# A hybrid attention and delta-rule block: the level products of the triangular inverse move 64 columns instead of 128

## The chip, the cores and the metric

The kernel runs on the 8 cores of one Trainium2 chip. Each core computes 64 of the 512 rows of the output by itself; no core talks to another. The metric is the device time of the slowest core in microseconds (us), the median of several runs.

## What is computed

One layer on 512 frames of width 1024, with 16 meta tokens ahead: LayerNorm, a projection into many parts, sliding-window attention with sinks beside a gated delta rule with 8 heads, a merge by gates, an output projection, LayerNorm, a SwiGLU feed-forward and a last LayerNorm. The part that matters here is the delta rule. For each chunk of positions and each head the reference solves a unit lower triangular system:

```python
lmat = jnp.where(strict, jnp.einsum('bhnid,bhnjd->bhnij', kb, kc) * decay, 0.0)
amat = lmat + jnp.eye(CHUNK, dtype=jnp.float32)
rhs = jnp.concatenate([vc * bc[..., None], kb * jnp.exp(g)[..., None]], axis=-1)
sol = lax.linalg.triangular_solve(amat, rhs, left_side=True, lower=True, unit_diagonal=True)
...
v_new = u_i - jnp.einsum('bhcd,bhde->bhce', w_i, s)
o = jnp.einsum('bhcd,bhde->bhce', q_i, s) + jnp.einsum('bhij,bhje->bhie', a_i, v_new)
s = s * gl[..., None, None] + jnp.einsum('bhcd,bhce->bhde', k_i, v_new)
```

## The kernel before

**Chunks.** The kernel works the delta rule in chunk 0 (the 16 meta tokens, in squares of 32) and chunks 1 to 4 of 128 positions. The 8 heads go in two groups g of 4, and every stage of `delta` is done for g = 0 and then for g = 1: four matmuls on TensorE, one per head, into one bank of PSUM, and then VectorE or ScalarE reads the bank of all four heads at once.

**The inverse.** Instead of solving, the kernel builds the inverse of the 128x128 triangle by doubling blocks. At level l the inverse is known in diagonal blocks of size 2^l (tile `X`, its transpose in `XT`), and the block below each pair is filled: stage `y` multiplies the triangle (`U`) by `X`, and VectorE takes of the product the columns of the even blocks, times a mask, into `Y` (L1467, 64 columns per head); stage `z` multiplies `XT` by `Y`, VectorE subtracts the result from the even blocks of `X` (L1477) and transposes it into `XT` (L1533, L1537). Levels 1 to 5 have 128x128 weights; level 6, the last one, is a product of 64x64 already. All products are float32. In the trace each float32 matmul appears as two records of MATMUL and two of LDWEIGHTS, so one stage of one group is 8 records of each.

**The order.** TensorE's order is fixed by a list (`plan`, L190): the stages of the two groups alternate, and between them stand steps of other work by shares (`BEHIND`): in chunks 1 and 2 one step of the column projections at a time (L796, two float32r matmuls with 256 moving columns), in chunks 3 and 4 blocks of 512-column products with 64x128 weights (L826, 8 records in a run). `y` of level 1 waits for the first transposed inverse (`X`, L1450), which ends a chain of four VectorE operations (L1445, L1448, L1449, L1450) per group. `y` of a later level waits for `z` of the level before, `z` waits for `y` and for the transpose.

**Weights and DMA.** SyncE streams weights in blocks of 512 KB into slots that become free as the program goes on. From L826's later groups on (after the delta rule) TensorE works down these blocks to the end.

The matmuls stand in the table at L953 to L969, all issued by L970; L1464 and L1467 are VectorE's side. In `y`, `square` is the whole product of 128 columns in PSUM and `left` its first 64 columns.

Of the kernel before, what the change touches and what calls it, by code (L numbers as in the profile page):

```python
# [110 lines left out]
def levels_of(n):  # L111

    return (P if n else META).bit_length() - 1


def rows_of(stage, n):

    return 1 << levels_of(n) if stage[0] in "yz" and int(stage[1:]) == levels_of(n) - 1 else chunk_of(n)[1]


def turns_before(n):

    return sum(levels_of(m) - 1 for m in range(n))
# [218 lines left out]
def build(nc, xseq, meta, wstream, consts, cols, rows, short, out):  # L342
    with ExitStack() as ctx:
# [62 lines left out]
        y = keep("y", [P, KT, OWN])  # L406
# [51 lines left out]
        U = at_work("U", [P, 2, 4, P])  # L458
        XT = at_work("XT", [P, 2, 4, P])
        X = at_work("X", [P, 2, 4, P])  # L460
        Y = at_work("Y", [P, 2, 4, P])
# [109 lines left out]
        def wait_free(eng, *key):  # L571

            bank, before = use[key]
            if before:
                eng.wait_ge(taken[bank], before)
# [6 lines left out]
        def wait_taken(eng, *key):  # L582
            bank, before = use[key]
            eng.wait_ge(taken[bank], before + 1)
# [30 lines left out]
        def kv_heads(n, first, head):  # L615

            return kv_rest[:, n - 1, first + head, :] if n else kv_meta[:, first + head, :]

        def heads(t, g, c, w):
            return t[:c, g, :, :w]  # L620

        def bank4(key, c, w):
            return ps[:c, use[key][0], :].rearrange("p (h t) -> p h t", h=4)[:, :, :w]
# [62 lines left out]
        def col_target(b):  # L686
            j = b - B_AKV
            return (akT, avT)[j // 2][:, j % 2, :] if b < B_GQ else q_cols[:, b - B_GQ, :]

        def unit(a):  # L690

            return divmod(a, 2)
# [68 lines left out]
        def _(pe):  # L761
# [135 lines left out]
            def delta(stage_, n, g):  # L897
                c = rows_of(stage_, n)
                key = (stage_, n, g)
                bank = use[key][0]  # L900
                last = levels_of(n) - 1
                if stage_ in "kv" and n == 0:
                    pe.wait_ge(silu_done, GH if stage_ == "k" else NKV)
                wait_free(pe, *key)
                kind, level = stage_[0], int(stage_[1:] or 0)
                if kind == "d":
                    pe.wait_ge(tri_ready, 2 * n + g + 1)
                    nc.tensor.matmul(bank4(key, c, c), cst[:c, C_GT, :c], heads(tri_la, g, c, c),  # L908
                                     start=True, stop=True).then_inc(filled[bank], 1)
                    return  # L910
                if kind == "q":
                    pe.wait_ge(q_ready, 1)
                elif kind == "y":
                    if level == 1:
                        pe.wait_ge(inverse_turned[g], turns_before(n) + 1)
                    else:
                        wait_taken(pe, f"z{level - 1}", n, g)
                elif kind == "z":
                    wait_taken(pe, f"y{level}", n, g)
                    pe.wait_ge(inverse_turned[g], turns_before(n) + level)  # L920
                elif kind in "sr":
                    wait_taken(pe, "t", n - 1, g)
                elif kind == "p":
                    wait_taken(pe, f"z{last}", n, g)
                    if n:
                        pe.wait_ge(r_ready[g], n)
                    else:
                        pe.wait_ge(vtok_ready[g], 1)
                elif kind == "o":
                    wait_taken(pe, "p", n, g)  # L930
                    wait_taken(pe, "w", n, g)
                elif kind == "t":
                    pe.wait_ge(kdec_ready[g], n + 1)
                    wait_taken(pe, "p", n, g)
                elif kind == "f":
                    pe.wait_ge(o_ready[g], 1)
                for j in range(4):
                    head = 4 * g + j
                    wide = ps[:c, bank, j * P:(j + 1) * P]
                    square = ps[:c, bank, j * P:j * P + c]  # L940
                    h2 = c // 2
                    left = square[:, 0:h2]
                    half_rows = slice(h2 if c == P else 0, c)
                    full = ps[:, bank, j * P:(j + 1) * P]
                    queries = full[OROWS]
                    if kind in "kv":
                        mm = nc.tensor.transpose(wide, kv_heads(n, GH * (kind == "v"), head), ident)  # L947
                    elif kind == "q":
                        mm = nc.tensor.matmul(queries, q_own[:, head, :], ident, start=True, stop=True)
                    elif kind == "f":  # L950
                        mm = nc.tensor.transpose(full[:, 0:OWN], oraw[OROWS, g, j, :], ident[OROWS, OROWS])
                    else:
                        dst, lhs, rhs = {  # L953
                            "g": lambda: (square, kv_heads(n, 0, head), kv_heads(n, 0, head)),
                            "w": lambda: (full[:, 0:OWN], kv_heads(n, 0, head), q_own[:, head, :]),


                            "y": lambda: (square, U[:c, g, j, :c], X[:c, g, j, :c])
                                 if level < LEVELS - 1 else
                                 (left[h2:c], U[:h2, g, j, h2:c], X[:h2, g, j, :h2]),  # L960
                            "z": lambda: (square.rearrange("p (i t) -> p i t", i=2), XT[:c, g, j, :c],
                                          Y[:c, g, j, :h2].unsqueeze(1).to_broadcast([c, 2, h2])) if level < last else
                                 (left[:h2], Y[half_rows, g, j, :h2], XT[half_rows, g, j, h2:c]),
                            "s": lambda: (wide, kv_heads(n, 0, head), state[:, head, :]),
                            "p": lambda: (wide, XT[:c, g, j, :c], vtok[:c, g, j, :]),
                            "r": lambda: (queries, q_own[:, head, :], state[:, head, :]),
                            "o": lambda: (queries, AT[:, g, j, :], vnew[:, g, j, :]),
                            "t": lambda: (full, ktok[n % 2][:c, g, j, :], vnew[:c, g, j, :]),
                        }[kind]()  # L969
                        mm = nc.tensor.matmul(dst, lhs, rhs, start=True, stop=True)  # L970
                mm.then_inc(filled[bank], 1)
# [10 lines left out]
            def scores(a):  # L982
                pr, e = unit(a)
                if a == 0:
                    wait_taken(pe, "col", B_AKV + 1)
                    wait_taken(pe, "fold", GROUP_AT["aq", 0])
                wait_free(pe, "scores", a)
                part = slice(DH * e, DH * (e + 1))
                for ip in range(2):
                    q = aqT[part, 4 * pr + 2 * ip:4 * pr + 2 * ip + 2, :].rearrange("p i t -> p (i t)")  # L990
                    mm = nc.tensor.matmul(ps[:, 3, ip * WKEYS:(ip + 1) * WKEYS], q, akT[part, pr, :],
                                          start=(ip == 0), stop=(ip == 1), skip_group_check=True)
                mm.then_inc(filled[3], 1)
# [43 lines left out]
            for what, *at in steps:  # L1037
# [24 lines left out]
                elif what == "att":  # L1062
                    a, s = at
# [211 lines left out]
        def _(dve):  # L1275
# [142 lines left out]
            def delta(stage_, n, g):  # L1418
                c = rows_of(stage_, n)
                key = (stage_, n, g)  # L1420
# [39 lines left out]
                elif kind == "y" and int(stage_[1:]) < LEVELS - 1:  # L1460
                    wait_filled(dve, *key)
                    level = int(stage_[1:])
                    blocks = lambda t: t.rearrange("p h (b s) -> p h b s", s=1 << level)
                    src = bank4(key, c, c).rearrange("p h (b two s) -> p h b two s", two=2, s=1 << level)[:, :, :, 0]  # L1464
                    at = P // 2 * ((level - 1) % 2)
                    pairs = cst[:c, C_LEVEL + (level - 1) // 2, at:at + c // 2].unsqueeze(1)
                    take(tt(blocks(heads(Y, g, c, c // 2)), src, blocks(pairs.to_broadcast([c, 4, c // 2])), ALU.mult), *key)  # L1467
                elif kind == "z":
                    wait_filled(dve, *key)
                    level, h2 = int(stage_[1:]), c // 2  # L1470
# [38 lines left out]
                elif kind == "t":  # L1509
                    s = state[:, hs, :]  # L1510
# [324 lines left out]
```

## Time and profile before

| | |
|---|---|
| median of 3 runs | 530.6 us (529.18 to 534.33) |
| the profiled execution, its own time | 525.61 us |
| spans of its 8 cores | 517.8 to 523.4 us, core 7 the longest |
| mean granted TensorE clock of its cores | 0.938 (core 7) to 0.949 (core 5) |
| TensorE busy with matmuls / weight loads (core 3) | 457.0 us (87%) / 343.5 us (66%) |
| VectorE, ScalarE, GpSimd busy | 300.0, 124.7, 47.6 us |
| HBM read | 83.68 MB, 161 GB/s over the span |

PE is TensorE's matmuls, PEld its weight loads, DVE VectorE, ACT ScalarE, POOL GpSimd. PEclk is the granted share of TensorE's full clock: 1.00 is 2.4 GHz and 0.50 is 1.2 GHz. The page shows core 3 (span 523.0 us); the answers of the trace are of core 7 (523.4 us) where nothing else is said. In a row of stretches the first number after the times is the length, and x counts the records that touch the stretch.

### The profile page before, as it was taken

What the parts mean: (1) busy time and instruction counts of PE and PEld (TensorE: products, weight loads), DVE (VectorE), ACT (ScalarE), POOL (GpSimd) and SP (SyncE); (2) the same over time, 40 slices, a digit from 0 to 9 for tenths busy, and PEclk for the clock granted to TensorE, in tenths of its full rate; (3) what the DMA queues carried; (4) which work ended last, traced back from release to release, by engine and by line L of the source; (5) the groups of instructions that cost most, each with busy time, mean ns of one, the idle gap of its engine ahead of it and who ended that gap; (6) DMA issues with size and microseconds to landing.
All of it is one profiled execution on the core that took longest, in us unless ns stands there. A gap on an engine that the chain in (4) does not pass through costs nothing.

```text
span 523.0 us, 7691 instructions; the slowest of 8 cores (517.8 to 523.4 us)
## 1 busy us (share of the span) xinstructions
PE 457.0 (87%) x3057; PEld 343.5 (66%) x3057; DVE 300.0 (57%) x542; ACT 124.7 (24%) x229; POOL 47.6 (9%) x48
## 2 busy tenths in 40 slices
PE   5388999999997979888997998868997898999994
PEld 1388999989996878878983885635875433433431
DVE  4995656796566677697779564665664622100002
ACT  2305745453243510130030001422111100111100
POOL 1000000030000500050039000300000100000000
PEclk9999979999997889999999798999998988989997
DMA  7941412312132111151059992858322999999970
GB/s 228 273 147 49 133 41 86 115 42 82 41 103 100 40 40 42 38 159 47 2 158 274 331 344 101 266 148 247 105 81 76 290 324 343 318 317 351 332 242 20
DMA packets 24308, 84.69 MB, mean 162 GB/s; under 512 B 2817, under 2 KB 3201, under 8 KB 24273
## 3 DMA queue, kind: packets, MB, share of 16 engines
q1 hardware_dynamic: 24274, 84.21, 51.0%
q8 instruction: 24, 0.39, 0.3%
q14 instruction: 10, 0.08, 0.1%
HBM read 83.68 MB, written 0.26 MB: 161 GB/s over the span
## 4 chain that ended last, share of the span: by engine, by line
PE 58%; DVE 18%; issue 17%; ACT 4%; DMA 1%; POOL 0%; SPq 0%; POOLq 0%; DVEq 0%; ACTq 0%
PE ps L970 22%; PE ps L769 18%; PE ps L826 8%; PE ps L796 3%; PE ps L947 2%; DVE XT L1449 1%; DMA xin<-in_xseq 1%; PE ps L908 1%; DVE XT L1448 1%; DVE state L1512 1%; DVE dec L1459 1%; DVE st L1294 1%; DVE X L1450 1%; DVE low_wst L1357 1%; DVE U L1445 1%
## 5 line engine op out<-in xcount | busy, mean ns | idle before, releaser
L769 PE MATMUL ps<-hT,whi 128*128 128x264 f32 x544 | 108.1, 299 | 5.8 <-DVE hT L1368 3.6
L769 PEld LDWEIGHTS ps<-hT,whi 128*128 128x128 f32 x544 | 88.4, 198 | 7.3 <-DVE low_wst L1357 2.4
L769 PE MATMUL ps<-hT,low_wst 128*128 128x264 f32 x272 | 79.7, 293 | 0.0
L970 PE MATMUL ps<-X,U 128*128 128x128 f32 (+3 forms) x432 | 52.4, 267 | 11.1 <-DVE X L1450 10.2
L970 PEld LDWEIGHTS ps<-X,U 128*128 128x128 f32 (+3 forms) x432 | 46.3, 178 | 19.9 <-issue 18.4
L769 PEld LDWEIGHTS ps<-hT,low_wst 128*128 128x128 f32 x272 | 53.8, 198 | 0.0
L970 PE MATMUL ps<-Y,XT 128*128 128x128 f32 (+1 forms) x352 | 45.0, 280 | 1.7 <-issue 1.6
L970 PEld LDWEIGHTS ps<-Y,XT 128*128 128x128 f32 (+1 forms) x352 | 41.4, 193 | 3.8 <-issue 3.0
L1391 DVE SCALAR_TENSOR_TENSOR cacc<-cbuf,col,cacc 128x528 f32<-128x528 f32 x48 | 36.9, 769 | 1.7
L1357 DVE TENSOR_TENSOR low_wst<-wst,whi 128x1024 fp32r<-128x1024 f32 x29 | 35.2, 1221 | 2.8 <-ACT whi L1088 2.5
L796 PE MATMUL ps<-hT,whi 128*128 128x256 f32 (+1 forms) x96 | 33.9, 366 | 0.9 <-ACT cbuf L1112 0.9
L1683 POOL TENSOR_TENSOR knorm<-kss,half 128x4 f32<-128x4 f32 (+1 forms) x10 | 10.1, 1008 | 264.4 <-DVE kss L1429 263.9
L1467 DVE TENSOR_TENSOR Y<-ps,cst 128x256 f32<-128x256 f32 (+2 forms) x46 | 18.2, 395 | 22.2 <-PE ps L970 21.6
L1088 ACT ACTIVATE whi<-wst 128x1024 fp32r<-128x1024 f32 x29 | 30.0, 1049 | 0.0
L1574 DVE TENSOR_TENSOR hid<-sgate,ps 128x256 f32<-128x256 f32 (+1 forms) x6 | 2.4, 399 | 46.3 <-ACT sgate L1190 46.3
L1477 DVE TENSOR_TENSOR X<-X,ps 128x256 f32<-128x256 f32 (+1 forms) x44 | 17.7, 402 | 16.7 <-PE ps L970 15.9
L796 PE MATMUL ps<-hT,low_wst 128*128 128x256 f32 (+1 forms) x96 | 26.7, 291 | 0.0
L1533 DVE STREAM_TRANSPOSE XT<-X 128x512 f32<-128x512 f32 (+1 forms) x36 | 24.0, 666 | 1.2
L1112 ACT ACTIVATE cbuf<-ps,col 128x528 f32<-128x528 f32 x16 | 11.2, 699 | 51.9 <-PE ps L769 51.9
L796 PEld LDWEIGHTS ps<-hT,whi 128*128 128x128 f32 x96 | 18.8, 196 | 3.4 <-issue 2.9
L1174 ACT ACTIVATE stage<-ps 128x512 f32<-128x512 f32 (+1 forms) x12 | 6.9, 575 | 55.7 <-PE ps L826 55.7
L1389 DVE TENSOR_SCALAR cacc<-cbuf,col 128x528 f32<-128x528 f32 x16 | 7.9, 495 | 21.0 <-ACT cbuf L1112 14.8
(265 smaller groups left out, 690.8 us busy)
## 6 DMA issues: line engine op xcount, KB each, us to landing
wst<-in_wstream SPq DMA_DIRECT2D x66, 512.0 KB, 9.2
more_kv<-in_wstream SPq DMA_DIRECT2D x25, 512.0 KB, 9.8
more_h<-in_wstream SPq DMA_DIRECT2D x24, 512.0 KB, 11.1
more_whi<-in_wstream SPq DMA_DIRECT2D x18, 512.0 KB, 17.5
more_work<-in_wstream SPq DMA_DIRECT2D x8, 512.0 KB, 14.0
more_att<-in_wstream SPq DMA_DIRECT2D x6, 512.0 KB, 13.4
more_ktok<-in_wstream SPq DMA_DIRECT2D x4, 512.0 KB, 12.3
xin<-in_xseq SPq DMA_DIRECT2D x3, 512.0 KB, 8.7
```

The costliest lines, as they stand in the source:

```text
L769: mm = nc.tensor.matmul(dst, w, v[:, k, at:at + n], start=start and m == 0, stop=stop and m == 2)
L796: mm = nc.tensor.matmul(dst, w, hT[:, :, k, at:at + n], start=(k == 0 and m == 0), stop=(k == KT - 1 and m == 1))
L826: mm = nc.tensor.matmul(ps[OWN * h:OWN * (h + 1), bank, 0:wide], acts[:, per * k + t, :], w[:, (2 * t + h) * wide:(2 * t + h + 1) * wide], ...
L947: mm = nc.tensor.transpose(wide, kv_heads(n, GH * (kind == "v"), head), ident)
L970: mm = nc.tensor.matmul(dst, lhs, rhs, start=True, stop=True)
L1088: nc.scalar.activation(whi[:, b % RING, :], raw_block(b), ACT.Copy).then_inc(w_hi, 1)
L1112: nc.scalar.activation(dst, ps[:, bank:bank + 2, 0:HALF], ACT.Identity, bias=col[:, COL_KV + j:COL_KV + j + 1]).then_inc(taken[bank], 1)
L1357: nc.vector.tensor_tensor(low_block(b), raw_block(b), whi[:, b % RING, :].bitcast(F32), ALU.subtract).then_inc(w_lo, 1)
L1391: ins = nc.vector.scalar_tensor_tensor(out=acc, in0=src, scalar=tap, in1=acc, op0=ALU.mult, op1=ALU.add)
L1467: take(tt(blocks(heads(Y, g, c, c // 2)), src, blocks(pairs.to_broadcast([c, 4, c // 2])), ALU.mult), *key)
L1477: take(tt(old, old, new, ALU.subtract), *key)
L1533: tell(nc.vector.transpose(heads(XT, g, c, c), heads(X, g, c, c)), inverse_turned[g], value)
```

## The change

Stage `y` of levels 1 to 5 moves only the even blocks of `X`, through a strided pattern (runs of 2^l elements, 2^l left out between them), and writes them side by side into the left 64 columns of the head's part of the bank. Stage `z` moved the 64 columns of `Y` twice, side by side; it now moves them once. VectorE reads the product of `y` as contiguous columns; what it reads of `z` is as before. In chunk 0 the same holds with 16 columns for 32. Nothing else changes: no instruction is added, removed or moved.

```diff
+        def even_blocks(t, level):
+
+            return t.rearrange("p (b two s) -> p b two s", two=2, s=1 << level)[:, :, 0]
...
-                            "y": lambda: (square, U[:c, g, j, :c], X[:c, g, j, :c])
+                            "y": lambda: (left, U[:c, g, j, :c], even_blocks(X[:c, g, j, :c], level))
                                  if level < LEVELS - 1 else
                                  (left[h2:c], U[:h2, g, j, h2:c], X[:h2, g, j, :h2]),
-                            "z": lambda: (square.rearrange("p (i t) -> p i t", i=2), XT[:c, g, j, :c],
-                                          Y[:c, g, j, :h2].unsqueeze(1).to_broadcast([c, 2, h2])) if level < last else
+                            "z": lambda: (left, XT[:c, g, j, :c], Y[:c, g, j, :h2]) if level < last else
                                  (left[:h2], Y[half_rows, g, j, :h2], XT[half_rows, g, j, h2:c]),
...
-                    src = bank4(key, c, c).rearrange("p h (b two s) -> p h b two s", two=2, s=1 << level)[:, :, :, 0]
+                    src = blocks(bank4(key, c, c // 2))
```

The order of TensorE in the first levels of chunk 3, before the change (the number behind a row's tiles is the output's partitions by columns, then how many instructions follow each other; `X,U` is stage `y`, `Y,XT` stage `z`):

```order
L970 MATMUL ps<-X,U 128x128 x8
L970 MATMUL ps<-Y,XT 128x128 x8
L970 MATMUL ps<-X,U 128x128 x4
L826 MATMUL ps<-wst,own 64x512 x4
L970 MATMUL ps<-X,U 128x128 x4
L970 MATMUL ps<-Y,XT 128x128 x8
```

And the same place with the change, whose lines are three or four further down:

```order
L973 MATMUL ps<-X,U 128x64 x8
L973 MATMUL ps<-Y,XT 128x64 x8
L973 MATMUL ps<-X,U 128x64 x4
L830 MATMUL ps<-wst,own 64x512 x4
L973 MATMUL ps<-X,U 128x64 x4
L973 MATMUL ps<-Y,XT 128x64 x8
```

Every matmul stands where it stood; only the columns of the level products are halved.

## Rows read from the trace of the kernel before

**Rows 1.** The page: busy time, and the clock in 40 slices.

```profile
PE 457.0 (87%) x3057; PEld 343.5 (66%) x3057; DVE 300.0 (57%) x542; ACT 124.7 (24%) x229; POOL 47.6 (9%) x48
...
PEclk9999979999997889999999798999998988989997
```

**Rows 2.** Groups by line and form: shapes, xcount | busy us, mean ns | idle before.

```profile
L970 PE MATMUL ps<-X,U 128*128 128x128 f32 x320 | 44.8, 288 | 9.1 <-DVE X L1450 8.7
L970 PE MATMUL ps<-Y,XT 128*128 128x128 f32 x320 | 44.1, 292 | 2.4 <-issue 2.2
...
L970 PE MATMUL ps<-XT,Y 64*64 64x64 f32 x64 | 5.3, 223 | 2.1 <-issue 2.1
```

**Rows 3.** Timeline of PE, 355 to 362 us: start, length, instruction, shapes, xcount.

```profile
356.33 2.00 PE L970 MATMUL ps<-q_own,kv_rest 128*128 128x64 f32 x16
...
360.12 2.05 PE L970 MATMUL ps<-X,U 128*128 128x128 f32 x16
```

**Rows 4.** Timeline of PE on core 0: the decay sums, 8 columns each.

```profile
66.74 3.60 PE L892 MATMUL ps<-la,cst 32*128 32x8 f32 x30
```

**Rows 5.** Stretches, L970 alone: length, PE and PEld busy (x), PEclk, DMA.

```profile
286.90:290.30 3.40, 3.40 (x16) 3.40 (x17) 0.50 1.02 330
299.10:301.00 1.90, 1.90 (x16) 1.77 (x16) 1.00 1.05 323
```

**Rows 6.** Stretches around L892: PE, PEld, DVE, ACT, POOL busy (x), PEclk, DMA.

```profile
60.20:63.90 3.70, 3.70 (x32) 3.58 (x30) 1.79 (x8) 3.64 (x6) 0.00 (x0) 1.00 0.19 78
63.90:66.50 2.60, 2.60 (x24) 2.56 (x23) 2.53 (x4) 2.59 (x5) 0.00 (x0) 1.00 0.56 165
66.50:67.95 1.45, 1.45 (x10) 1.45 (x9) 1.42 (x3) 1.43 (x4) 0.00 (x0) 0.52 0.21 76
68.20:73.30 5.10, 5.10 (x24) 5.10 (x24) 3.06 (x5) 0.92 (x2) 0.00 (x0) 0.50 0.00 0
```

**Rows 7.** Stretches of the inverse of chunk 1, columns as in Rows 6.

```profile
178.00:182.40 4.40, 2.81 (x22) 2.40 (x21) 4.19 (x7) 1.33 (x2) 0.00 (x0) 1.00 0.32 122
182.60:189.30 6.70, 5.51 (x25) 5.43 (x26) 4.43 (x8) 0.00 (x0) 0.00 (x0) 0.50 0.00 0
189.50:208.05 18.55, 17.50 (x152) 17.11 (x151) 13.77 (x28) 1.26 (x2) 0.00 (x0) 1.00 0.10 30
208.05:211.20 3.15, 3.15 (x37) 2.69 (x36) 1.39 (x4) 0.76 (x2) 0.00 (x0) 1.00 0.02 5
```

**Rows 8.** Stretches of the inverse of chunk 2, columns as in Rows 6.

```profile
231.00:235.30 4.30, 1.86 (x15) 1.49 (x13) 4.09 (x7) 0.00 (x0) 0.00 (x0) 1.00 0.21 84
...
236.80:255.87 19.07, 19.07 (x168) 18.87 (x167) 14.17 (x30) 0.64 (x2) 0.00 (x0) 1.00 0.09 28
255.87:260.40 4.53, 4.53 (x51) 4.05 (x51) 2.29 (x7) 0.76 (x2) 0.00 (x0) 1.00 0.02 5
```

**Rows 9.** Stretches of the inverse of chunk 3, columns as in Rows 6.

```profile
281.60:284.90 3.30, 0.61 (x5) 0.64 (x6) 2.48 (x3) 0.35 (x1) 2.84 (x2) 1.00 1.04 364
285.10:291.70 6.60, 5.42 (x25) 5.15 (x25) 3.94 (x8) 0.09 (x1) 0.00 (x0) 0.50 0.99 319
291.90:312.00 20.10, 19.89 (x147) 15.69 (x147) 12.28 (x26) 0.60 (x1) 0.00 (x0) 1.00 0.98 333
```

**Rows 10.** Timeline of PE at the first L826 run in chunk 3.

```profile
290.42 1.73 PE L970 MATMUL ps<-X,U 128*128 128x128 f32 x8
292.08 1.94 PE L826 MATMUL ps<-wst,own 128*64 128x512 f32 x8
```

**Rows 11.** Stretches of the inverse of chunk 4, columns as in Rows 6.

```profile
359.00:363.50 4.50, 3.59 (x26) 2.39 (x23) 1.18 (x4) 0.72 (x2) 0.00 (x0) 1.00 0.56 207
363.50:369.60 6.10, 6.00 (x51) 5.57 (x48) 3.78 (x8) 1.11 (x3) 0.00 (x0) 1.00 0.06 22
```

**Rows 12.** Groups of VectorE by form, columns as in Rows 2.

```profile
L1467 DVE TENSOR_TENSOR Y<-ps,cst 128x256 f32<-128x256 f32 x40 | 17.0, 424 | 16.7 <-PE ps L970 16.2
L1477 DVE TENSOR_TENSOR X<-X,ps 128x256 f32<-128x256 f32 x40 | 16.9, 421 | 17.5 <-PE ps L970 16.8 <-DVE XT L1537 0.2
```

## Prediction, on record before the result

> **What bounds the kernel now.** I read the page first. TensorE has matmuls in flight for 457.0 us of 523.0, VectorE is busy for 300.0 [rows 1]. So the time is TensorE's, except where it waits for a chain of VectorE. Then the groups by form: the products that the change touches are 640 records, 320 of `X,U` and 320 of `Y,XT`, in flight for 44.8 and 44.1 us [rows 2]. What counts is not how long one is in flight (288 ns) but how closely they follow each other, and for this I read the timeline and the stretches. Last the granted clock: it is at 9 tenths or more of full speed in most slices [rows 1], and falls to 0.50 for some microseconds at a time, among other places inside the inverse of chunks 1 and 3 [rows 7, 9].
>
> **What the change takes off TensorE.** The obvious sum is: half the columns, half the time. The trace speaks against it. At the full clock 16 records with 128 weight columns and 128 moving columns take 1.90 us, 119 ns each [rows 5]; in the timeline 16 of them end 2.05 us after the first starts, and 16 with the same weights but only 64 moving columns take 2.00 us [rows 3]. With 8 moving columns, 30 records take 3.60 us [rows 4]; less the last one's flight (some 0.25 us) that is 3.35 / 29 = 115 ns each. So 8, 64 and 128 columns have one pace, and it is that of the weight loads, which the change keeps: 640 before, 640 after. I take **0 us** for the pace.
>
> The Trainium skill, page "TensorE: Matmul & The Clock Gate", section "Back-to-back issue gap", gives for isolated matmuls a gap that falls in proportion to the moving columns. By it the 640 records would save about half of their pace, some 35 us; the rows decide against it.
>
> What can become shorter is the end of each group: VectorE waits until the last record is done. Rows for the bounds: a record of 64x64 weights and 64 columns is 223 ns in flight against 288 ns for 128x128 [rows 2], at most 65 ns; the 64-column group above ended only 0.05 us sooner than the 128-column one, all told [rows 3]. There are 80 such groups (5 levels, 2 stages, 2 head groups, 4 chunks): between 0 and 80 x 0.065 = -5.2 us, and where TensorE is dense VectorE's earlier start is worth nothing. I take **0 us**.
>
> VectorE reads 64 columns per head in both stages, strided for `y` and contiguous for `z`, and takes 424 and 421 ns [rows 12]. The change makes the first like the second: 40 x 3 ns, nothing. The strided reading of `X` by TensorE has no row. Below, it costs nothing. Above, a 64-column record may need twice its streaming time: at the pace of the 128-column records, which stream twice as much within their 119 ns, that is still hidden behind the weight load. I take 0. In chunk 0 (32 rows, 16 columns for 32) the groups stand between 264-column matmuls of the projections; 0.
>
> **What it does to the clock.** TensorE's granted clock is not constant, and the rows show what went ahead of each fall and rise. It falls after a stretch in which TensorE mostly waited: 2.81 us busy of 4.40 before 182.6 us [rows 7], 0.61 of 3.30 before 285.1 us [rows 9]. But it also falls where TensorE waited for nothing. From 63.9 us on the 8-column products stand back to back, PE 2.60 busy of 2.60 and PEld 2.56 of 2.60, with the clock at 1.00; at 66.5 us it is at 0.50, and stays there until 73.3 us, after a stretch of nothing but 264-column matmuls [rows 6]. Before these products (60.2 to 63.9 us) the engine was no busier, and the clock held. What differed is how much was streamed: a queue full of weight loads with few moving columns does not hold the clock. And it does not come back by itself: in chunks 1 and 3 the first half-clock stretches have waits in them (5.51 busy of 6.70, 5.42 of 6.60), and what brings the clock back is a dense run of 128-column products [rows 7, 9, 5].
>
> The change puts dense weight loads with 64 columns in place of exactly these runs. So I expect: (1) the falls stay; (2) once at 0.50 the clock does not rise in a run of level products, but only when 128-column or 512-column matmuls follow each other again; (3) in chunk 2, where TensorE works 1.86 us of 4.30 today and the clock holds [rows 8], 8 of the 15 records are `X,U`, and with half their columns the clock falls too.
>
> At half clock the pace is 3.40 us for 16 records, **213 ns** [rows 5], and it does not depend on the columns either: of the 30 8-column records, the last 7 fill most of the 1.45 us from 66.5 us, some 207 ns each [rows 6].
>
> **The sum.**
> - Chunk 1, 189.50 to 208.05 us: 152 records (128 of level products, the rest L796 in pairs), now 18.55 us at full clock [rows 7]. At half: 152 x 0.213 = 32.4. VectorE's 13.77 us fit in either. **+13.8**
> - Chunk 2, 236.80 to 255.87: 168 x 0.213 = 35.8 against 19.07 [rows 8]. **+16.7**
> - The last levels (3.15 and 4.53 us [rows 7, 8]), products of 64x64 that do not change, between L796 pairs: from 0 (clock back at once) to +7.7 (half clock to their end). Near them are the first 128-column products of the next stage, so I take a quarter: **+2**
> - Chunk 3: the half clock of today lasts to 291.7. It now lasts through 8 records of `X,U` and the L826 run: 8 x 0.1 + 1.8 (1.94 us doubled, nearly) = **+2.6** [rows 10]. At least 0; at most the whole of 291.90 to 312.00, +20 [rows 9].
> - Chunk 4: today 3.59 us busy of 4.50 and no fall [rows 11]; 16 of its 26 records now have 64 columns. If it falls, 363.50 to 369.60 doubles, +6; if not, 0. **+3**
>
> 38.1 us. Against the profiled execution's 525.6 that gives 563.7; the median of the runs is 5.0 above it, 530.6, and my forecast is for such a median: 530.6 + 38.1 = **568.7 us**. No cover absorbs it: while TensorE is at half pace in chunks 1 and 2, no one else is late, DMA included (10% and 9% busy), and after the delta rule TensorE works down weight blocks that are already there.
>
> **The rivals.**
> - *The clock goes by how much of the time TensorE has work, weight loads included.* Then nothing falls that does not fall today, and the result is 530.6 less 0 to 5.2: 529. For it: all the falls but one follow waits. Against it: the one at 66.5 us [rows 6]. Chance 0.12. This is also what the Trainium skill's page on the clock gate says under "Why this matters for your kernels" (keep TensorE busy, avoid idle gaps); it would make this change harmless, and the stretch from 63.9 us disagrees.
> - *Faster.* The streaming sets the pace, and 64-column records follow each other faster. Where TensorE is dense VectorE is the next limit: 18.55 - 13.77, 19.07 - 14.17 and about 5 each in chunks 3 and 4, together -20: 510 us. Condition: at full clock a 64-column record with 128 weight columns is paced well under 112 ns; rows 3 and 4 show that it is not. Chance 0.03.
> - *The clock comes back halfway through each inverse*, carried by the L796 pairs: +15 instead of +30 and nothing in chunk 4: about 546. Against: 3 or 4 of 20 records are L796. Chance 0.12.
> - *It also stays down through chunk 3 or 4*, when the L826 runs don't lift it or it falls again behind them: +20 more, 588. Chance 0.10.
> - *The change doesn't do what it says:* the order shows 128x64 in place of 128x128 for all of them, so no chance of its own.
>
> **How the numbers follow.** The forecast has 0.63. The range runs from the halfway case to the case with chunk 3 lost, 546 to 588; what is left out is the unaffected clock, the faster one and the tails. About 1% (5 us) is what can be told from no change. Faster by over 1% has 0.04 (the faster rival, and a little of the group ends), within 1% 0.10, slower 0.86.
>
> **What would show it.** In the profile of the changed kernel: the mean clock falls from 0.94 to about 0.87 (some 80 us more of the span at half clock: 32 and 36 us in chunks 1 and 2, the rest in the smaller terms); the clock digits in the slices of chunks 1 and 2 go from 8 and 9 to 5 and 6; 16 records of `X,U` or `Y,XT` take 1.9 us where the clock is 1.00 and 3.4 us where it is 0.50. I am wrong if such a run stands at 0.50 and the clock rises behind it, if it is clearly shorter than 1.9 us at 1.00, or if the clock of chunk 2 holds.

## The result: 8.8% slower, and where it went

The changed kernel took 575.1 us, the median of 4 runs (573.9 to 576.3); the kernel before, run beside it, 529.9 us (524.5 to 534.3). The ratio is 1.088, with a 95% interval of 1.078 to 1.099. (In some executions the cores of one half of the chip show a lower clock than the other half and take longer; the ratio leaves these out, and so it is not quite that of the medians, 1.085.) The forecast was 568.7, its range 546 to 588.

The profiled execution took 573.87 us (before: 525.61); its cores span 559.8 to 572.0 us. The page of the changed kernel (core 6), the same lines as [rows 1]:

```profile
PE 506.2 (88%) x3057; PEld 384.2 (67%) x3057; DVE 300.1 (52%) x542; ACT 124.6 (22%) x229; POOL 47.6 (8%) x48
...
PEclk9999899999969555885559979797999978988887
```

The instruction counts are those of before and VectorE works as long as before, but TensorE has matmuls in flight for 506.2 us instead of 457.0. The clock digits say why: before, none is under 7; now slices 14 to 16 and 19 to 21 are at 5. Each slice is 14.3 us, so these are 186 to 229 and 257 to 300 us from the start, the inverses of chunks 1 and 2. (Slice 12, at 6, lies ahead of the inverses.)

The groups by form on core 7, against [rows 2]:

```profile
L973 PE MATMUL ps<-Y,XT 128*128 128x64 f32 x320 | 57.2, 351 | 1.6 <-issue 1.3
L973 PE MATMUL ps<-X,U 128*128 128x64 f32 x320 | 57.1, 343 | 9.5 <-DVE X L1453 9.0
...
L1470 DVE TENSOR_TENSOR Y<-ps,cst 128x256 f32<-128x256 f32 x40 | 17.0, 424 | 33.0 <-PE ps L973 32.1
L1480 DVE TENSOR_TENSOR X<-X,ps 128x256 f32<-128x256 f32 x40 | 16.8, 421 | 32.1 <-PE ps L973 31.6
```

The 640 records are as many as before, each moves half as much, and each is *longer* in flight: 343 and 351 ns for 288 and 292. VectorE's two reads take the same 424 and 421 ns [rows 12]. Stretches of core 7 (length, then PE, PEld, DVE, ACT, POOL busy with their counts, then the clock, the DMA share and GB/s): the waits at the start of chunk 1's inverse, its levels 1 to 5, a piece of these in which TensorE never waits, and the last level with the start of the next stage, against [rows 7]:

```profile
178.00:185.00 7.00, 4.23 (x33) 3.82 (x32) 6.34 (x9) 1.64 (x3) 0.00 (x0) 1.00 0.43 147
184.50:223.00 38.50, 37.49 (x175) 37.42 (x176) 17.97 (x35) 1.26 (x2) 0.00 (x0) 0.51 0.05 15
192.00:219.00 27.00, 27.00 (x130) 27.00 (x128) 11.84 (x23) 1.26 (x2) 0.00 (x0) 0.50 0.06 20
223.00:230.50 7.50, 7.50 (x46) 6.47 (x46) 1.85 (x5) 0.76 (x2) 0.00 (x0) 0.50 0.00 0
```

Up to 185 us TensorE partly waits and then the clock falls, as before. What is new is the rest: 27 us of TensorE busy from end to end, and the clock does not rise. Before, it was back after 6.7 us [rows 7]. The same in chunk 2, against [rows 8], where before nothing fell:

```profile
250.00:253.70 3.70, 1.51 (x12) 1.19 (x10) 3.49 (x7) 0.00 (x0) 0.00 (x0) 0.96 0.09 34
253.70:290.00 36.30, 35.91 (x169) 35.95 (x169) 14.16 (x30) 0.64 (x2) 0.00 (x0) 0.50 0.05 15
```

And chunk 3, then chunk 4, against [rows 9, 10, 11]:

```profile
325.30:335.30 10.00, 8.71 (x34) 6.13 (x33) 4.57 (x9) 0.00 (x0) 0.00 (x0) 0.50 0.97 327
335.60:345.00 9.40, 9.23 (x71) 7.56 (x70) 5.80 (x11) 0.60 (x1) 0.00 (x0) 1.00 1.01 356
...
403.00:406.50 3.50, 2.60 (x21) 2.17 (x20) 1.18 (x4) 0.72 (x2) 0.00 (x0) 1.00 0.81 281
406.50:425.00 18.50, 18.16 (x140) 14.81 (x138) 12.29 (x23) 1.75 (x4) 0.00 (x0) 1.00 0.19 65
```

In chunk 3 the clock is back behind the first run of 512-column products; in chunk 4 it did not fall on this core, though its matmuls have 64 columns too.

**Where the 47 us of core 7 are.** The starts of the first `X,U` group and of the first 128-column group behind the inverse (`state,kv_rest`), read from the timelines of both kernels, cut the span into pieces (us):

| piece | before | after | difference |
|---|---|---|---|
| to the inverse of chunk 1 | 180.9 | 182.6 | +1.7 |
| inverse, chunk 1 / 2 / 3 / 4 | 30.3 / 26.5 / 38.7 / 33.9 | 46.3 / 46.1 / 40.4 / 31.9 | +16.0 / +19.6 / +1.7 / -2.0 |
| between the inverses, three pieces | 21.1, 21.2, 41.4 | 22.0, 23.1, 42.8 | +0.9, +1.9, +1.4 |
| from the last inverse to the end | 129.4 | 135.5 | +6.1 |
| span | 523.4 | 570.7 | +47.3 |

### The profile page after: what moved, and what is told of

Same layout as the page of the kernel before. It is cut to its first block, busy times and chain, and to the rows that moved or that the text cites. A ratio compares the mean times of both kernels' runs of the same rounds, so it can differ in the third digit from the quotient of the medians.

```text
span 572.0 us, 7691 instructions; the slowest of 8 cores (559.8 to 572.0 us)
## 1 busy us (share of the span) xinstructions
PE 506.2 (88%) x3057; PEld 384.2 (67%) x3057; DVE 300.1 (52%) x542; ACT 124.6 (22%) x229; POOL 47.6 (8%) x48
## 4 chain that ended last, share of the span: by engine, by line
PE 61%; issue 16%; DVE 16%; ACT 4%; DMA 1%; POOL 0%; SPq 0%; POOLq 0%; DVEq 0%; ACTq 0%
PE ps L973 26%; PE ps L773 16%; PE ps L830 8%; PE ps L800 4%; PE ps L951 1%; DVE XT L1452 1%; DMA xin<-in_xseq 1%; DVE XT L1451 1%; PE ps L912 1%; DVE low_wst L1360 1%; DVE state L1515 1%; DVE dec L1462 1%; DVE st L1297 1%; DVE X L1453 1%; DVE U L1448 1%
## 5 line engine op out<-in xcount | busy, mean ns | idle before, releaser
L773 PE MATMUL ps<-hT,whi 128*128 128x264 f32 x544 | 106.1, 295 | 6.6 <-DVE hT L1371 3.6
L773 PEld LDWEIGHTS ps<-hT,whi 128*128 128x128 f32 x544 | 86.8, 194 | 8.0 <-DVE low_wst L1360 3.3
L973 PE MATMUL ps<-X,U 128*128 128x64 f32 (+3 forms) x432 | 66.1, 313 | 11.2 <-DVE X L1453 10.3
L973 PEld LDWEIGHTS ps<-X,U 128*128 128x128 f32 (+3 forms) x432 | 61.9, 229 | 20.6 <-issue 19.6
L973 PE MATMUL ps<-Y,XT 128*128 128x64 f32 (+1 forms) x352 | 58.9, 335 | 1.8 <-issue 1.4
L973 PEld LDWEIGHTS ps<-Y,XT 128*128 128x128 f32 (+1 forms) x352 | 57.5, 254 | 3.2 <-issue 2.4
L773 PEld LDWEIGHTS ps<-hT,low_wst 128*128 128x128 f32 x272 | 52.8, 194 | 0.0
L800 PE MATMUL ps<-hT,whi 128*128 128x256 f32 (+1 forms) x96 | 40.2, 431 | 0.9 <-ACT cbuf L1115 0.9
L800 PE MATMUL ps<-hT,low_wst 128*128 128x256 f32 (+1 forms) x96 | 31.1, 336 | 0.0
L800 PEld LDWEIGHTS ps<-hT,whi 128*128 128x128 f32 x96 | 23.3, 243 | 3.6 <-issue 2.8
L800 PEld LDWEIGHTS ps<-hT,low_wst 128*128 128x128 f32 x96 | 23.4, 244 | 1.2 <-issue 1.2
## 6 DMA issues: line engine op xcount, KB each, us to landing
more_whi<-in_wstream SPq DMA_DIRECT2D x18, 512.0 KB, 16.7
more_work<-in_wstream SPq DMA_DIRECT2D x8, 512.0 KB, 13.8
```

What stands on the lines that cost most here:

```text
L773: mm = nc.tensor.matmul(dst, w, v[:, k, at:at + n], start=start and m == 0, stop=stop and m == 2)
L800: mm = nc.tensor.matmul(dst, w, hT[:, :, k, at:at + n], start=(k == 0 and m == 0), stop=(k == KT - 1 and m == 1))
```

## The experiments

The theory: half the columns do not shorten a record's pace, and under weight loads with few columns the clock, once it has fallen, does not rise. Rivals: the strided pattern is slow to read; the pace itself suffers; `y` or `z` alone is to blame. Experiments run beside one another shared their runs of the kernel before: 532.5 us beside runs 1, 3, 4 and 5, 534.3 beside 2, 7, 8 and 9, 531.3 beside 6, 10 and 11. In the rows below the products of `y` and `z` stand at L986, and the 512-column products at L840.

**1. The pattern with all the columns.** Both stages move 128 columns again, `y` the even blocks twice through the new pattern. VectorE reads contiguous columns.

```diff
-                            "y": lambda: (left, U[:c, g, j, :c], even_blocks(X[:c, g, j, :c], level))
+                            "y": lambda: (square.rearrange("p (i b s) -> p i b s", i=2, s=1 << level), U[:c, g, j, :c],
+                                          even_blocks(X[:c, g, j, :c], level).unsqueeze(1).to_broadcast(
+                                              [c, 2, h2 >> level, 1 << level]))
```

> 128 columns through the new pattern: y moves the even blocks of X twice, side by side, through the strided pattern, and z moves Y twice as in the kernel before; VectorE reads the first 64 columns of y as one piece, as in the changed kernel. Clock theory (the loss is half clock, since 64-column products neither hold nor bring back TensorE's clock): 528 to 531 us, mean clock about 0.94, the inverses of chunks 1 and 2 take 30 and 27 us again. Rival, the strided reading of X or the contiguous columns in PSUM are what costs: 540 to 575 us, with 16 records of X,U over 1.9 us at clock 1.00.

533.4 us (528.2 to 534.5), level with the kernel before, though 2 us above what I had expected. Core 7, the dense parts of chunks 1 and 2:

```profile
189.00:209.00 20.00, 18.95 (x171) 18.35 (x170) 14.67 (x30) 2.02 (x4) 0.00 (x0) 1.00 0.09 27
237.00:256.00 19.00, 19.00 (x168) 18.69 (x167) 14.31 (x30) 0.53 (x2) 0.00 (x0) 1.00 0.08 29
```

168 records in 19.00 us, 113 ns each, as before (168 in 19.07 [rows 8]). Runs of 2 elements cost TensorE nothing, nor does the other layout in PSUM. So all of the loss comes with the number of columns.

**2. The columns without the pattern.** `y` moves the first 64 columns of `X`, contiguous. It leaves out the even blocks of the other half, so the output is not the layer's; the instructions, shapes and waits are those of the changed kernel.

```diff
-                            "y": lambda: (left, U[:c, g, j, :c], even_blocks(X[:c, g, j, :c], level))
+                            "y": lambda: (left, U[:c, g, j, :c], X[:c, g, j, :h2])
```

> The changed kernel with one difference: y moves the first 64 columns of X as one piece instead of the even blocks, so that the output isn't the layer's (y computes the wrong half of the product; every instruction, shape and wait is kept). Clock theory: as the changed kernel, 571 to 578 us, the inverses of chunks 1 and 2 take 46 us each. Rival, the strided reading adds to the loss: faster than the changed kernel by over 3 us in those stretches.

574.2 us (five runs: four at 571.7 to 575.6, one at 610.8), the ratio to before 1.074 (1.070 to 1.078); and on core 7 the same stretch at half clock:

```profile
192.00:219.00 27.00, 27.00 (x128) 27.00 (x129) 12.25 (x23) 1.26 (x2) 0.00 (x0) 0.50 0.06 20
```

With run 1 this closes the case of the pattern from both sides.

**3. and 4. One stage at a time.** `y` with 64 columns and `z` with 128, then the other way round.

> Only stage y moves 64 columns, through the strided pattern; stage z moves its 64 columns twice as before. Clock theory: the mean of the columns moved is 96; the weight loads still set the pace. If that is enough to bring the clock back after the waits at the start of chunks 1 and 2, 530 us; if not, as in the changed kernel, 560 to 575. My guess, by the stretches of the changed kernel that stayed at 0.50 with L800's 256 columns among them: the clock comes back late or not at all in chunk 1, 545 to 570. Rival, each 64-column record costs by itself: half of the 45 us, 552, in equal parts over all chunks.

> Only stage z moves 64 columns; stage y moves all 128 columns of X contiguously and VectorE reads them strided, as in the kernel before. The clock theory expects the same as of the kernel with y alone halved, within 10 us, since it counts columns and not which stage has them. Rival, the strided pattern of y is the cause: this kernel is then at 530 and the one with y halved carries the loss.

535.95 us (530.87 to 557.2) and 537.56 us (529.55 to 540.24), medians 3.5 and 5.1 us above the kernel before, with ranges wider than that, so that neither is told from no change: the first is far below the 545 to 570 that I had expected. The mean clock of their cores is 0.912 to 0.948 and 0.927 to 0.951, where the changed kernel has 0.844 to 0.864. In the trace of the first, chunk 2 now falls at about 237 us, but is back within 7; in the second the half clock of chunk 1 lasts 10 us (186 to 196) on six cores, for the 3 to 7 of before. When every other group has 128 columns, that is enough to bring the clock back. The harm is not in either stage, and the two halves do not add up to the whole: at most some 9 us against 45.

**5. Only levels 3 to 5 with 64 columns.** (`few_y` and `few_z` choose, by chunk n and level, between the new form and the old, here and below.)

```diff
+def few_y(n, level):
+    return level > 2
```

> Levels 1 and 2 move 128 columns as before, levels 3 to 5 move 64 as in the change, in all chunks: 60% of the halved products of chunks 1 to 4 stay halved (384 of 640 records). Clock theory: the waits of VectorE stand ahead of level 1, so the clock comes back in levels 1 and 2 as before, and from there the 64-column products only have to hold it, which they did in chunk 4 of the changed kernel at full clock: 527 to 533 us, mean clock 0.93 to 0.94. If 64 columns cannot hold it either, chunks 1 and 2 fall to half clock from level 3 on: 550 to 560. Rival, each 64-column record costs by itself: 60% of 45 us, 557.

541.6 us (528.6 to 542.5), above the 527 to 533 that I had expected. In the profiled execution four cores stand at a third level of the clock, 0.81, for 65 to 72 us of the last part, and end at 538.6 to 540.7 us; the other four, without it, end at 524.6 to 529.9. The kernel before has this level too, and it comes up again below. What the edit does is in chunk 1, whose inverse takes 36.6 to 36.8 us on all cores, for 29.1 to 30.3 before. Core 3:

```profile
191.30:204.20 12.90, 11.86 (x105) 11.63 (x104) 10.46 (x20) 1.26 (x2) 0.00 (x0) 1.00 0.14 43
204.30:224.60 20.30, 20.30 (x106) 19.27 (x106) 7.07 (x17) 1.46 (x4) 0.00 (x0) 0.50 0.00 1
...
243.30:269.70 26.40, 24.56 (x222) 23.80 (x222) 19.15 (x40) 1.39 (x4) 0.00 (x0) 1.00 0.06 21
```

The clock comes back over levels 1 and 2, holds through level 3, falls at 204 in the 64-column levels and stays down for 20 us. In chunk 2 (the last row) nothing falls on this core, and the same 64-column levels run at 1.00, with no wait in them. In chunk 1 there is one. The timeline around it (the idle time before a group in brackets), core 3 of this run, and then the same place on core 3 of the kernel before:

```profile
204.00 1.65 PE L986 MATMUL ps<-Y,XT 128*128 128x64 f32 x8 [1.04 <-issue]
```

```profile
204.68 1.13 PE L970 MATMUL ps<-Y,XT 128*128 128x128 f32 x8 [1.04 <-issue]
```

The same wait of 1.04 us before `z` of level 4. Between products of 128 columns the clock stood it (all 8 cores have this wait, on core 7 inside the stretch of 18.55 us at 1.00 [rows 7]); between products of 64 it fell, on all 8 cores, within some 2 us of the wait. So the picture that few columns do not hold the clock was too simple. Here dense products of 64 columns *held* it; they neither carried it over this wait nor brought it back.

**6. Only level 1 with 64 columns.** The same switch, `return level == 1`.

> Level 1 alone moves 64 columns, levels 2 to 5 move 128 as before, no filling. Clock theory: the clock now also falls at the start of chunk 2, and in both chunks comes back in level 2, once 128-column products follow each other: chunk 1 some 2 us longer than before, chunk 2 some 4 us, 533 to 539 us. Rival, each 64-column record costs by itself: 128 of 640 records, +9, but spread evenly and with the clock as before.

537.2 us (530.4 to 573.6), inside the expected range; the ratio is 1.012 with an interval of 0.994 to 1.031, not told from no change. Core 7, chunk 1:

```profile
184.50:194.00 9.50, 8.81 (x40) 8.74 (x41) 5.52 (x10) 0.00 (x0) 0.00 (x0) 0.50 0.00 0
194.30:210.00 15.70, 14.65 (x129) 14.39 (x128) 11.34 (x22) 1.26 (x2) 0.00 (x0) 1.00 0.10 35
```

Half clock as long as level 1 lasts, and back once level 2 streams 128 columns. In chunk 2 it falls on every core at 237 to 241 us, at the narrow groups behind the wait, and is back within 7 to 10 us. Step (3), the fall of chunk 2, needs no more than level 1.

**7. Only chunks 3 and 4 with 64 columns.** The switch is `return n > 2`.

> 64 columns in chunks 3 and 4 alone, 128 as before in chunks 0 to 2. Clock theory: chunk 3 loses some 2 us, since the half clock after its wait lasts through the first L830 run, chunk 4 loses nothing or gains 0.4: 530 to 534 us. Rival, each 64-column record costs by itself: half of 45 us, 553.

542.1 us (539.7 to 553.2), ratio 1.013 (1.008 to 1.018), where I had expected 530 to 534. Two cores of one run, in chunk 3:

```profile
290.95 3.65 PE L986 MATMUL ps<-Y,XT 128*128 128x64 f32 x16 [0.65 <-issue]
294.39 1.91 PE L986 MATMUL ps<-X,U 128*128 128x64 f32 x8
296.23 3.68 PE L840 MATMUL ps<-wst,own 128*64 128x512 f32 x8
299.85 1.54 PE L986 MATMUL ps<-X,U 128*128 128x64 f32 x6
```

```profile
286.40 3.65 PE L986 MATMUL ps<-Y,XT 128*128 128x64 f32 x16 [1.27 <-issue]
289.85 1.92 PE L986 MATMUL ps<-X,U 128*128 128x64 f32 x8
291.69 3.44 PE L840 MATMUL ps<-wst,own 128*64 128x512 f32 x8
295.06 1.10 PE L986 MATMUL ps<-X,U 128*128 128x64 f32 x8
```

Core 0 above, core 3 below: the same order, and the run of 512-column products takes 3.4 to 3.7 us in both, so both enter it at half clock. On core 3 the next 8 records take 1.10 us (full clock), on core 0 they go on at 0.2 us each, and the stretch from 288 to 315 us is at 0.50. Six of the eight cores stayed down for 27 us, two came back. In the changed kernel all eight came back here. One short wide run in a stream of narrow ones can lift the clock or not; I had forecast that it does.

**8. to 11. No waits.** If a wait causes the fall, matmuls without purpose in its place should save the narrow products. Ahead of the named steps (stage and level, chunk, group of heads; `p` is a step of the first chain) the kernel multiplies the identity by itself, 128 columns, into a free bank, that many times. First the changed kernel, and the kernel before, with six places filled:

```diff
+FILL = {("y1", 1, 0): 5, ("y1", 1, 1): 5, ("z4", 1, 0): 4, ("y1", 2, 0): 2, ("y1", 2, 1): 7, ("y1", 3, 1): 12}
...
+                for _ in range(FILL.get(key, 0)):
+                    nc.tensor.matmul(ps[:, 2, 0:P], ident, ident, start=True, stop=True)
```

> The changed kernel, all its 64-column products, with matmuls on the identity (128 columns, their result unused, into bank 2 of PSUM) in TensorE's waits: 5 and 5 before y of level 1 and 4 before z of level 4 in chunk 1, 2 and 7 in chunk 2, 12 in chunk 3. No product and no wait of the kernel is changed. Clock theory: what makes the change slow is the fall in those waits, from which 64 columns do not bring the clock back; without the fall they hold it. So the loss goes: 524 to 534 us, the inverses of chunks 1 and 2 take 27 to 30 us at clock 1.00. If 64-column products lose the clock by themselves, without a wait, the inverses stay above 40 us and the time above 560.

> The kernel before with the same filling of the waits. Clock theory: the half clock at the start of the inverses of chunks 1 and 3 (6.7 and 6.6 us long, half of them lost) does not come: 3 us saved in each, less what the filling delays, 523 to 528 us against 530; the filled after-kernel within 2 us of this one. Rival, the identity products only add work: 531 to 534.

Both missed their ranges. The changed kernel took 544.5 us (544.2 to 571.9), where it took 575.1 unfilled and 524 to 534 was expected. The kernel before took 533.2 (523.2 to 535.2), where 523 to 528 was expected and the rival, that the fillers only add work, had 531 to 534: by its time alone the filling did nothing for it. In its trace the half clock at the start of chunks 1 and 3 is gone on all cores (inverses of 27.6 to 28.6 and 36.3 to 36.7 us, for 29.1 to 30.3 and 38.1 to 38.7), some 3 us in all; but on six cores the inverse of chunk 4 takes 33.6 to 33.9 us for 32.3, and the spread of the runs hides the rest. Core 4 of the changed kernel, chunk 1; then its core 3, chunk 1, chunk 2, and the part of chunk 2 behind the last filler:

```profile
183.20:210.90 27.70, 26.74 (x242) 25.89 (x240) 20.56 (x40) 2.45 (x5) 0.00 (x0) 1.00 0.12 39
```

```profile
189.20:212.80 23.60, 23.60 (x113) 23.60 (x112) 10.14 (x19) 1.26 (x2) 0.00 (x0) 0.50 0.07 23
242.90:269.30 26.40, 26.11 (x237) 25.37 (x237) 19.15 (x40) 1.39 (x4) 0.00 (x0) 1.00 0.06 21
247.00:266.00 19.00, 19.00 (x169) 19.00 (x169) 13.99 (x29) 0.64 (x2) 0.00 (x0) 1.00 0.08 29
```

Chunk 2 runs at 1.00 on all cores, with 64 columns in every level. The last row has no filler in it and no wait: 169 records in 19.00 us, where 128 columns had 168 in 19.07 [rows 8]. In chunk 1 core 4 held and the others fell at 185 to 191, where short waits were left. Core 3 waits 0.61, 0.44 and 0.81 us between 182 and 188 us, the last of them ahead of `z` of level 1; core 4 has only the 0.81. So I filled these as well, and places of chunk 3:

```diff
+FILL = {("p", 0, 0): 12, ("y1", 1, 0): 7, ("y1", 1, 1): 6, ("z1", 1, 0): 3, ("z4", 1, 0): 4,
+        ("y1", 2, 0): 2, ("y1", 2, 1): 7, ("y1", 3, 1): 13, ("z1", 3, 0): 5, ("z6", 3, 0): 7}
```

> The changed kernel, all its 64-column products, with the waits filled further: 12 identity matmuls before p of chunk 0; 7, 6 and 3 before y of level 1 and z of level 1 in chunk 1 and 4 before z of level 4; as before in chunk 2; 13, 5 and 7 before y and z of level 1 and z of level 6 in chunk 3. In the first filling core 4 held the clock through chunk 1 (27.7 us) and the others lost it in what was left of the waits. Clock theory: now all cores hold it in chunks 1 and 2 with 64 columns, 28 and 26.5 us, and the cores that aren't at 13/16 of the clock in the last part end at 505 to 515 us; median of the runs 518 to 530. If 64-column products lose the clock by themselves after some time, chunk 1 or 2 is above 35 us.

> The kernel before with the same further filling. Clock theory: the half clock from 163 to 173 us, at 187 and at 286 us goes, some 10 us saved against the kernel before on cores at the same clock in the last part: 518 to 530 us. The kernel with 64 columns and this filling is within 2 us of it, ahead by the 0.4 us per chunk by which the groups of 64 columns end sooner.

The changed kernel with this filling: **520.8 us** (7 runs: six at 515.6 to 526.2, one at 570.1), against 531.3 for the kernel before beside it; ratio 0.986, interval 0.971 to 1.001. The kernel before with the same filling: 525.7 (515.9 to 528.4). Core 7 of the first, stretches of the inverses of chunks 1, 2, 3 and 4:

```profile
181.50:208.40 26.90, 26.44 (x238) 25.35 (x236) 19.74 (x39) 2.02 (x4) 0.00 (x0) 1.00 0.07 21
231.00:255.80 24.80, 24.55 (x226) 23.78 (x224) 17.64 (x37) 1.40 (x4) 0.00 (x0) 1.00 0.06 22
279.00:313.00 34.00, 32.87 (x263) 27.00 (x261) 20.79 (x42) 3.63 (x11) 2.43 (x2) 1.00 0.97 331
355.00:386.90 31.90, 29.93 (x234) 23.63 (x232) 18.35 (x41) 4.61 (x14) 0.00 (x0) 1.00 0.30 100
```

And chunks 1 and 2 of the second, with 128 columns:

```profile
182.50:209.50 27.00, 26.54 (x237) 25.35 (x236) 19.73 (x39) 2.02 (x4) 0.00 (x0) 1.00 0.06 21
232.00:257.00 25.00, 24.74 (x226) 23.93 (x224) 17.72 (x38) 1.40 (x4) 0.00 (x0) 1.00 0.06 23
```

In the changed kernel this takes back the whole loss, but for the one run at 570.1, whose trace is not on record. It also settles what 64 columns are worth at a clock of 1.00: as many records in the same time, 238 in 26.90 us against 237 in 27.00, the same fillers among them. The spans of the cores are 509.2 to 513.8 and 509.4 to 515.5 us. The medians are 5 us apart where I had expected 2, but the times of the two kernels overlap and are not told apart. By the traces, on cores whose clock holds, the inverses take 28.4, 26.4, 36.1 and 31.9 us with 64 columns and 28.5, 26.5, 36.4 and 32.3 with 128: the change by itself is worth some 0.9 us, and what is better than before beyond that comes from the filled waits. Chunk 4's inverse was not filled, and its clock fell there on three cores of the changed kernel (34.9 us) and on three of the other (33.6 to 34.0). The interval of the first touches 1.0, so that it beats the kernel before is likely, not shown. And a filler does two things at once: it takes a wait away and it adds 128 moving columns. Fillers with few columns were not run, so which of the two saves the clock is not shown.

## Why the prediction was right, and where it was not

**The pace (0 us).** Right. In the timeline of the changed kernel 16 records of `X,U` take 3.51 us at half clock and 8 take 1.80, so one more is (3.51 - 1.80) / 8 = 214 ns, where I had 213. At 1.00, in chunk 4, 16 take 2.00 us:

```profile
191.80 3.51 PE L973 MATMUL ps<-X,U 128*128 128x64 f32 x16
199.48 1.80 PE L973 MATMUL ps<-X,U 128*128 128x64 f32 x8
...
403.27 2.00 PE L973 MATMUL ps<-X,U 128*128 128x64 f32 x16
```

Against 2.05 us with 128 columns [rows 3]: 0.05 us a group, where VectorE waits for it, which is probably where the 0.9 us of run 10 come from; the rival "faster" is out. The figure that the Trainium skill gives for isolated matmuls ("TensorE: Matmul & The Clock Gate", section "Back-to-back issue gap") does not hold for these: 168 records in 19.07 us with 128 columns [rows 8] and 169 in 19.00 with 64 (run 8) are one pace, 112 to 114 ns, the pairs of L796 among them in both.

**Chunk 1 and 2, levels 1 to 5 (+13.8, +16.7).** Right in size. From the first `X,U` to the first 64x64 product: 180.9 to 208.1 before and 182.6 to 223.5 after in chunk 1, 232.3 to 255.8 and 250.9 to 291.9 in chunk 2; +13.7 and +17.5.

**The last levels (+2).** Too small. The clock came back only after the first groups of the next stage: at 233 and at 301 us. The 64x64 levels took 5.4 us (before 3.2) and 5.1 us (before 3.0), +4.4. (The bound of 7.7 was read too wide: the stretch of 4.53 us [rows 8] reaches 1.6 us into the next stage.) More came from the pieces behind the inverses, which I had as unchanged, +0.9 and +1.9.

**Chunk 3 (+2.6).** +1.7 here, and the step itself, half clock through the run of 512-column products and no longer, is what the trace shows. But run 7 says that it need not be: on six cores of that kernel the run did not lift the clock, and the inverse took 47 us, for 38.1 before. I gave "It also stays down through chunk 3 or 4" 0.10, which was a fair price for what I could not see.

**Chunk 4 (+3).** Wrong: I had put half a chance on a fall at its start. The clock held on six cores, and the inverse took 31.9 us there, for 32.3 before (33.9 on core 7); cores 0 and 1, which fell at 427 us, lost 2.5. The step that failed is the rule behind it, "a queue full of weight loads with few moving columns does not hold the clock". With 8 columns that was seen [rows 6]. With 64 it is not so: such a stream held the clock in chunk 2 with no wait in it (19.00 us in run 8), and in chunk 4, where runs of 512-column products stand among the level products, it did with a wait of 0.90 us in it, at 406 us.

But "it holds while nothing waits" is not the whole of it either. This is core 0 of the changed kernel ahead of its fall at 426.8 us:

```profile
421.70:426.80 5.10, 5.10 (x36) 3.99 (x35) 1.76 (x4) 0.38 (x1) 0.00 (x0) 1.00 0.57 206
```

TensorE is busy from end to end, with level products of 64 columns and attention products of 144 and 256 columns, and the clock falls. Core 1 does the same, and so do three cores of run 10 in chunk 4. What makes it fall there is not known. The Trainium skill's advice on the same page, section "Why this matters for your kernels", to keep TensorE busy and avoid idle gaps, was my first rival's ground. It is half of what happened: with the waits filled nothing falls in chunks 1 to 3 of run 10, where the trace agrees, but 27 us without any wait did not bring the clock back.

**The end (0).** I had nothing there, and core 7 lost 6.1 us from the last inverse to the end. It is not the change's narrow products, since none is there:

```profile
497.00:567.00 70.00, 65.97 (x272) 22.36 (x268) 5.54 (x14) 6.77 (x13) 1.00 (x1) 0.81 0.70 230
```

A third level of the clock, 0.81, for 70 us. On cores 4 and 5 of the same execution it is absent; core 5 took 123.9 us from the last inverse to the end, for 125.3 before. In the profile of before the same level appears in pieces of 26 to 37 us altogether on each core.

So 38.1 us were forecast, and the medians are 45.2 apart (575.1 - 529.9), the spans of core 7 47.3. Of these 47.3, chunks 1 and 2 with their last levels came to 35.6 instead of 32.5, chunks 3 and 4 to about 0 instead of 5.6, and the rest is the late return of the clock behind each inverse (2.8), small pieces (1.7 and 1.4), and the level of 0.81 at the end (6.1). That 568.7 lies so near 575.1 is in part luck: what chunks 3 and 4 did not cost, the last levels, the late returns and the 0.81 did. The mean clock went to 0.844 to 0.864 rather than 0.87, with some 150 us of half clock on core 7 for 51 before; I had expected 80 us more and got 99.

**Open.** What puts cores at 0.81 in the last part is not settled; it is there in the profiles of nine of the thirteen kernels, and absent in those of run 4, of the kernel before with either filling and of the changed kernel with the fuller one. Nor is it settled how often one wide run lifts the clock, what takes it down in chunk 4 with no wait ahead, or what made single runs of five kernels take 557 to 611 us (y alone, level 1 alone, both fillings of the changed kernel, run 2), since none of these was the profiled one.

## What to carry to other kernels

Before halving the moving columns of a matmul, see in a stretch of the profile whether its pace is that of the weight loads; if it is, the halving gains next to nothing, and it takes from TensorE the streaming that carries its clock over waits and brings it back. Look for falls of the granted clock ahead of the stretch that is to be thinned out: what costs is not the fall but what comes after it. Where narrow matmuls must stay, try matmuls without purpose in the waits ahead of them: ten places did away with a loss of 45 us here, in six runs of seven.

## What the runs showed of the hardware that I had not expected

- **Holding the clock and raising it are two things.** 169 records, the level products among them with 64 columns, ran for 19.00 us at 1.00 without a fall, and 130 such records ran for 27.00 us at 0.50 without a rise, both with TensorE busy from end to end. A wait of 1.04 us in such a stream took the clock down; the same wait in a stream of 128 columns did not.
- **The two stages are not additive.** 64 columns in one of them cost 3.5 or 5.1 us (within the spread of the runs), in both 45; with every other group of 128 columns the clock returns.
- **The level of 0.81 comes to cores in pairs.** In every profile that has it, it starts and ends on cores 0 and 1 together, 2 and 3, 4 and 5, 6 and 7, within a few us: in the changed kernel on six cores but not on 4 and 5, in run 7 on 4 to 7, in run 6 on 2 and 3 alone. A core that has it for 70 us takes 12 us more for the last part (135.5 against 123.9 us, cores 7 and 5 of the changed kernel). The Trainium skill, same page, section "Seeing it yourself", describes a limit on peak current of 13/16 of the clock, 1.95 GHz, that takes a whole die once three of its cores run dense matmuls. The number is that of the rows (0.81), but here two cores of a die had it while the other two did not.
